# Cross attention: one value product a head, and the sample's scores and outputs in four column strips

**Profile.** The page is one execution under the profiler, slowest core; times in us unless marked ns, Lnnn a source line. Parts: engine busy times, 40 slices in busy tenths (PEclk is TensorE's granted clock), DMA queues, the critical chain, the costliest instruction groups (busy, mean ns, idle before and its releaser), DMA issues.

```text
span 950.0 us, 15092 instructions; the slowest of 8 cores (939.3 to 950.0 us)
## 1 busy us (share of the span) xinstructions
PE 892.0 (94%) x5857; PEld 846.4 (89%) x5857; DVE 539.4 (57%) x951; ACT 390.4 (41%) x714; POOL 517.3 (54%) x312
## 2 busy tenths in 40 slices
PE   3889799999999999999999999988999999999996
PEld 3768799999999999999988999755599899999995
DVE  4889857648548557566584225888413255443335
ACT  5455444353353453443455332054422235334442
POOL 3557386686686776766778543910000044667670
PEclk8999899999999999999999999999999899999998
DMA  8447041231232222312534430459284153767760
GB/s 247 151 133 221 23 133 46 89 128 51 89 111 68 89 76 83 110 58 77 155 105 128 171 101 15 144 168 301 92 267 176 45 194 104 236 221 233 232 202 33
DMA packets 36451, 125.99 MB, mean 133 GB/s; under 512 B 5089, under 2 KB 7649, under 8 KB 35265
## 3 DMA queue, kind: packets, MB, share of 16 engines
q1 hardware_dynamic: 35012, 118.32, 39.3%
q10 hardware_dynamic: 1239, 5.42, 1.7%
q0 software_dynamic: 128, 1.28, 0.5%
HBM read 118.83 MB, written 6.17 MB: 132 GB/s over the span
## 4 chain that ended last, share of the span: by engine, by line
PE 75%; DVE 14%; issue 4%; DMA 4%; ACT 3%; POOL 0%; DVEq 0%; SPq 0%; ACTq 0%
PE ps L585 16%; PE ps L587 15%; PE ps L586 15%; PE ps L918 6%; PE ps L932 6%; PE ps L1052 5%; PE ps L921 3%; DMA pb<-in_prompt_bias 2%; DVE sqt L1550 1%; DVE x L1522 1%; DVE rs L1444 1%; DVE hl L1457 1%; DVE hf L1469 1%; DMA Vc<-in_cache_v 1%; PE ps L895 1%
## 5 line engine op out<-in xcount | busy, mean ns | idle before, releaser
L1888 POOL TENSOR_TENSOR wl<-raw,wh 128x1024 fp32r<-128x1024 f32 (+1 forms) x146 | 334.6, 2307 | 195.3 <-ACT wh L1082 161.0
L1082 ACT CAST wh<-raw 128x1024 fp32r<-128x1024 f32 (+1 forms) x146 | 143.3, 988 | 100.9 <-PE ps L587 56.4
L585 PE MATMUL ps<-hh,wh 128*128 128x300 f32 (+2 forms) x464 | 143.4, 309 | 4.5 <-DVE hf L1512 4.5
L587 PE MATMUL ps<-hl,wh 128*128 128x300 f32 (+2 forms) x464 | 143.4, 309 | 0.0
L586 PE MATMUL ps<-hh,wl 128*128 128x300 f32 (+2 forms) x464 | 143.3, 309 | 0.0
L1888 POOL TENSOR_TENSOR wl<-wsum,wh 128x1024 fp32r<-128x1024 f32 x40 | 99.1, 2488 | 71.5 <-ACT wh L1082 71.5
L585 PE MATMUL ps<-hidh,wh 128*128 128x300 f32 x352 | 107.6, 306 | 1.8 <-DVE x L1522 1.2
L918 PE MATMUL ps<-h,wh 128*128 128x368 f32 x352 | 105.2, 366 | 1.8 <-DVE h L1801 1.8
L587 PE MATMUL ps<-hidl,wh 128*128 128x300 f32 x352 | 105.7, 300 | 0.0
L586 PE MATMUL ps<-hidh,wl 128*128 128x300 f32 x352 | 105.4, 299 | 0.0
L585 PE MATMUL ps<-hsumh,wh 128*128 128x300 f32 x320 | 96.1, 300 | 0.7 <-issue 0.7
(11 more groups left out here) (231 smaller groups left out, 1813.5 us busy)
## 6 DMA issues: line engine op xcount, KB each, us to landing
raw<-in_split SPq DMA_DIRECT2D x146, 512.0 KB, 4.5
whole<-in_whole SPq DMA_DIRECT2D x24, 512.0 KB, 10.0
wd<-in_direct SPq DMA_DIRECT2D x22, 512.0 KB, 5.0
pb<-in_prompt_bias SPq DMA_DIRECT2D x12, 281.2 KB, 8.7
Kc<-in_cache_k SPq DMA_DIRECT2D x4, 640.0 KB, 9.6
Vc<-in_cache_v SPq DMA_DIRECT2D x5, 512.0 KB, 10.5
x<-in_xT SPq DMA_DIRECT2D x4, 600.0 KB, 13.1
perm<-in_conv_places POOLq DMA_DIRECT2D x1, 1249.5 KB, 12.4
```

The costliest lines, as they stand in the source:

```text
L585: pe.matmul(out, w_hi, a_hi, start=first, stop=False, skip_group_check=more)
L587: return pe.matmul(out, w_hi, a_lo, start=False, stop=last, skip_group_check=more)
L1082: act.copy(wh[:, u % SLOTS, ks], src).then_inc(hi_done, 1)
L1888: pool.tensor_tensor(wl[:, u % SLOTS, ks], src, wh[:, u % SLOTS, ks].bitcast(F32), ALU.subtract).then_inc(lo_done, 1)
```

**Starting point.**

| What | Value |
| --- | --- |
| time, median of 3 runs | 951.75 us (950.47 to 1037.21) |
| the profiled execution, its own time | 951.83 us |
| its span on the slowest core (core 7) | 950.0 us; the 8 cores: 939.3 to 950.0 us |
| mean granted TensorE clock of that core | 0.975 |
| busy: PE, PE weight loads, DVE, ACT, POOL | 892.0, 846.4, 539.4, 390.4, 517.3 us |
| chain that ended last | PE 75%, DVE 14%, issue 4%, DMA 4%, ACT 3% |
| DMA | 125.99 MB, mean 133 GB/s |

**Computes.**

```python
N_MEM = 256
N_HEADS_X = 4
HEAD_DIM_X = D_MODEL // N_HEADS_X          # 256

def cross_attend(h, mk, mv, w_cq, w_co):
    B, T, _ = h.shape
    q = (h @ w_cq).reshape(B, T, N_HEADS_X, HEAD_DIM_X)
    s = jnp.einsum('bthe,bmhe->bhtm', q, mk).astype(jnp.float32) * (HEAD_DIM_X ** -0.5)
    p = jax.nn.softmax(s, axis=-1)
    o = jnp.einsum('bhtm,bmhe->bthe', p, mv.astype(jnp.float32)).reshape(B, T, N_HEADS_X * HEAD_DIM_X)
    return o.astype(h.dtype) @ w_co

yp = yp + cross_attend(rmsnorm(yp, xattn_norm[l]), mk, mv, w_cq[l], w_co[l])
ys = ys + cross_attend(rmsnorm(ys, xattn_norm[l]), cache_mem_k[l], cache_mem_v[l], w_cq[l], w_co[l])
```

**Patch.** For the prompt, the transposed probabilities of a head's two halves go to the two halves of one buffer, and one product of 176 columns a channel tile and memory tile takes the place of two of 88. Its output alternates between two PSUM banks, 5 and 3. The first output product comes in step 2, then one in every second step. For the sample, each head has its own strip of 32 columns of the array and 32 PSUM partitions: the scores take 2 products a head with 32 query columns as weights (the sample's 8, the rest unused), the outputs take 2 products a head with the probabilities as weights and 256 columns of values streaming. The outputs then have tokens on the partitions, and are copied to SBUF, transposed twice and copied to `co`. GpSimd's block matrix is gone. Semaphore names of two norms are also merged.

```diff
-    cqblk = cro("cqblk", [P, KT, HX * TS])
-    XT = cro("XT", [P, 2, MT * QROWS])
-    Xc = cro("Xc", [HX * TS, NMEM])
-    XTc = cro("XTc", [P, MT, HX * TS])
+    XT = cro("XT", [P, 2, MT, 2 * QROWS])
+    Xc = cro("Xc", [P, NMEM])
+    XTc = cro("XTc", [P, MT, P])
+    XO = cro("XO", [P, HDX])
+    def strip(i):
+        return slice(STRIP * i, STRIP * (i + 1))
...
         def sample_xscores():
-            pe.wait_ge(S("cqblk"), HX + 1)
             pe.wait_ge(S("cq_out"), KT)
             pe.wait_ge(S("cache_mem_in"), 32)
-            for k in range(KT):
-                mm = pe.matmul(ps[0:XR, 0, 0:NMEM], cqblk[:, k], cK[:, k], start=(k == 0), stop=(k == KT - 1))
+            for e in range(2):
+                for h in range(HX):
+                    mm = pe.matmul(ps[strip(h), 0, 0:NMEM], cq[:, 2 * h + e, 0:STRIP], cK[:, 2 * h + e],
+                                   start=(e == 0), stop=(e == 1))
...
-                mm = pe.transpose(ps[:, 1, m * XR:(m + 1) * XR], Xc[:, m * P:(m + 1) * P], ident[0:XR, 0:XR])
+                mm = pe.transpose(ps[:, 1, m * P:(m + 1) * P], Xc[:, m * P:(m + 1) * P], ident[:])
...
-        def sample_xoutput(half):
+        def sample_xoutput():
             pe.wait_ge(S("xct_out"), 1)
-            for k in range(half * KT // 2, (half + 1) * KT // 2):
-                h = k // 2
-                for m in range(MT):
-                    mm = pe.matmul(ps[:, 2, k * TS:(k + 1) * TS], cV[:, m, k * P:(k + 1) * P],
-                                   XTc[:, m, h * TS:(h + 1) * TS], start=(m == 0), stop=(m == MT - 1))
+            for m in range(MT):
+                for h in range(HX):
+                    mm = pe.matmul(ps[strip(h), 2, 0:HDX], XTc[:, m, strip(h)], cV[:, m, h * HDX:(h + 1) * HDX],
+                                   start=(m == 0), stop=(m == MT - 1))
             mm.then_inc(S("xco_done"), 1)
+
+        def sample_xback():
+            pe.wait_ge(S("xco_rows"), 1)
+            for e in range(2):
+                mm = pe.transpose(ps[:, 0, e * P:(e + 1) * P], XO[:, e * P:(e + 1) * P], ident[:])
+            mm.then_inc(S("xco_turned"), 1)
...
-        def xoutput(n):
-            h, _ = xsteps[n]
-            pe.wait_ge(S("xt_out"), n + 1)
-            if n:
-                pe.wait_ge(S("xo_out"), n)
+        def xoutput(h):
+            pe.wait_ge(S("xt_out"), 2 * h + 2)
+            if h >= 2:
+                pe.wait_ge(S("xo_out"), h - 1)
             for e in range(2):
                 for m in range(MT):
-                    mm = pe.matmul(ps[:, 5, e * QROWS:(e + 1) * QROWS], mv[:, m, h * HDX + e * P:h * HDX + (e + 1) * P],
-                                   XT[:, n % 2, m * QROWS:(m + 1) * QROWS], start=(m == 0), stop=(m == MT - 1))
+                    mm = pe.matmul(ps[:, 5 - 2 * (h % 2), e * NOWN:(e + 1) * NOWN],
+                                   mv[:, m, h * HDX + e * P:h * HDX + (e + 1) * P], XT[:, h % 2, m], start=(m == 0),
+                                   stop=(m == MT - 1))
...
             xturn(n)
-            if n:
-                xoutput(n - 1)
+            if n >= 2 and n % 2 == 0:
+                xoutput(n // 2 - 1)
             if n == 5:
                 sample_xturn()
             if n == 6:
-                sample_xoutput(0)
-        sample_xoutput(1)
-        xoutput(NX - 1)
-        pe.wait_ge(S("xo_out"), NX)
-        pe.wait_ge(S("xco_out"), 1)
+                sample_xoutput()
+        sample_xback()
+        xoutput(HX - 1)
+        pe.wait_ge(S("xo_out"), HX)
+        pe.wait_ge(S("xco_out"), 2)
...
+            if n == 7:
+                act.wait_ge(S("xco_done"), 1)
+                act.copy(XO[:], ps[:, 2, 0:HDX]).then_inc(S("xco_rows"), 1)
...
-        pool.wait_ge(S("so_done"), 1)
-        pool.memset(cqblk[:], 0.0).then_inc(S("cqblk"), 1)
-        pool.wait_ge(S("cqblk"), 1)
-        for h in range(HX):
-            pool.wait_ge(S("cq_out"), 2 * h + 2)
-            pool.tensor_copy(cqblk[:, 2 * h:2 * h + 2, h * TS:(h + 1) * TS], cq[:, 2 * h:2 * h + 2, 0:TS]
-                             ).then_inc(S("cqblk"), 1)
```

More of the change, by code:

```diff
@@ L59 @@
 CHUNK = T1 // 2
+STRIP = 32
 CHUNKS = [(0, CHUNK), (CHUNK, CHUNK)]
@@ L465, in own_norm @@
     def own_norm(name, what, n):
-        return S(f"own_{what}"), NORMS.index(name) * {"sq": KT, "added": KT - 2}.get(what, 1) + n
+        a_chunk = {"sq": KT, "added": KT - 2}.get(what, 1)
+        return S(f"norm_{what}"), (1 + 2 * NC + NORMS.index(name)) * a_chunk + n
     block = ctx.enter_context(nc.Block())
@@ L487, in direct_unit @@
             if d < DSLOTS:
-                sp.wait_ge(S("xo_done"), NX)
-                sp.wait_ge(S("xco_done"), 2)
+                sp.wait_ge(S("xo_done"), HX)
+                sp.wait_ge(S("xco_done"), 1)
             else:
@@ L906, in own_sums @@
             pe.matmul(ps[:, bank, 0:T2], ones[:], sq2[:, (KT - 1) % 4], start=False, stop=True
-                      ).then_inc(S("own_summed"), 1)
+                      ).then_inc(S("norm_summed"), 1)
         def split_tile(name, w, out, src, taken=None):
@@ L943, in _ @@
             project("out", w, mixT, 4)
-        XR = HX * TS
         def queries(w):
@@ L1333, in squares @@
                 act.wait_ge(*own_norm(name, "added", k - 4))
-            act.activation(sq2[:, k % 4] if k else rs2[:], x[:, k, 0:T2], ACT.Square).then_inc(S("own_sq"), 1)
+            act.activation(sq2[:, k % 4] if k else rs2[:], x[:, k, 0:T2], ACT.Square).then_inc(S("norm_sq"), 1)
         def root(name, bank):
@@ L1338, in root @@
             act.activation(rs2[:], ps[:, bank, 0:T2], ACT.Sqrt, bias=eps[:], scale=1.0 / D
-                           ).then_inc(S("own_std"), 1)
+                           ).then_inc(S("norm_std"), 1)
         for k in range(KT):
@@ L1354, in xturned, with xoutputs @@
             act.wait_ge(S("xt_done"), n + 1)
[L1355 to L1359, removed]
             h, t = xsteps[n]
-            act.wait_ge(S("xo_done"), n + 1)
-            act.copy(co[:, 2 * h:2 * h + 2, own_columns(t)], ps[:, 5, 0:2 * QROWS]
+            if h >= 2:
+                act.wait_ge(S("xo_done"), h - 1)
+            act.copy(XT[:, h % 2, :, t * QROWS:(t + 1) * QROWS], ps[:, 4, 0:MT * QROWS]
+                     .rearrange("p (m n) -> p m n", m=MT)).then_inc(S("xt_out"), 1)
+        def xoutputs(h):
+            act.wait_ge(S("xo_done"), h + 1)
+            act.copy(co[:, 2 * h:2 * h + 2, TS:T2], ps[:, 5 - 2 * (h % 2), 0:2 * NOWN]
                      .rearrange("p (e n) -> p e n", e=2)).then_inc(S("xo_out"), 1)
-        XR = HX * TS
         xexp(0)
@@ L1373, in _ @@
                 act.wait_ge(S("xcm_done"), 1)
-                act.activation(Xc[:], ps[0:XR, 0, 0:NMEM], ACT.Exp, bias=sstat[0:XR, 1:2], scale=HDX ** -0.5,
-                               accum_out=sstat[0:XR, 2:3]).then_inc(S("xc_exp"), 1)
+                act.activation(Xc[:], ps[:, 0, 0:NMEM], ACT.Exp, bias=sstat[:, 1:2], scale=HDX ** -0.5,
+                               accum_out=sstat[:, 2:3]).then_inc(S("xc_exp"), 1)
             if n == 6:
                 act.wait_ge(S("xct_done"), 1)
[L1379 to L1384, removed]
+                act.copy(XTc[:], ps[:, 1, 0:MT * P].rearrange("p (m n) -> p m n", m=MT)).then_inc(S("xct_out"), 1)
+            if n == 7:
+                act.wait_ge(S("xco_done"), 1)
+                act.copy(XO[:], ps[:, 2, 0:HDX]).then_inc(S("xco_rows"), 1)
+            if n >= 3 and n % 2:
+                xoutputs((n - 3) // 2)
+        act.wait_ge(S("xco_turned"), 1)
+        for e in range(2):
+            act.copy(co[:, e:KT:2, 0:TS], ps[:, 0, e * P:(e + 1) * P].rearrange("p (h n) -> p h n", h=HX)[:, :, 0:TS]
+                     ).then_inc(S("xco_out"), 1)
+        xoutputs(HX - 1)
         for k in range(KT):
@@ L1780, in own_add @@
                 dve.wait_ge(*own_norm(name, "added", k - 1))
-            dve.tensor_tensor(rs2[:], rs2[:], sq2[:, k % 4], ALU.add).then_inc(S("own_added"), 1)
+            dve.tensor_tensor(rs2[:], rs2[:], sq2[:, k % 4], ALU.add).then_inc(S("norm_added"), 1)
         def residual(name, lo=None):
@@ L1841, in _ @@
                 dve.wait_ge(S("xc_done"), 1)
-                minus_scaled_max(sstat[0:XR, 1:2], sstat[0:XR, 0:1], ps[0:XR, 0, 0:NMEM], "xcm_done")
+                minus_scaled_max(sstat[:, 1:2], sstat[:, 0:1], ps[:, 0, 0:NMEM], "xcm_done")
             if n == 5:
                 dve.wait_ge(S("xc_exp"), 1)
-                inverse(sstat[0:XR, 3:4], sstat[0:XR, 2:3])
-                dve.tensor_scalar(Xc[:], Xc[:], sstat[0:XR, 3:4], None, ALU.mult).then_inc(S("xcp_done"), 1)
+                inverse(sstat[:, 3:4], sstat[:, 2:3])
+                dve.tensor_scalar(Xc[:], Xc[:], sstat[:, 3:4], None, ALU.mult).then_inc(S("xcp_done"), 1)
         residual("co", h2_lo)
```

**Outcome.** Faster: a run takes 1.1% less time than it did.

The changed kernel takes 941.37 us, the median of 4 runs (940.33 to 959.3), against 951.62 us before: a ratio of 0.9893, with a 95% interval of 0.9877 to 0.9909.

A forecast was written before the change was run, and what follows sets the result against it. TensorE was taken to bound the kernel where the change acts. Savings of 2.3, 1.8 and 1.6 us less 1.2 given back make 4.5, plus 1 for the clock: 5.5 saved, 946.2 us, range 941.5 to 950.5.

The forecast's parts named there:

- 1 us for a shorter slow stretch: TensorE's clock in the cross attention: it falls again, but denser products may shorten the slow stretch, adding 1 us saved.
- TensorE bounds the kernel here and savings carry to the end: Query projections to output projection: waits run through TensorE's products nearly without a break, so time saved carries to the end.
- Merging the halves saves 2.3 us: Prompt output products: eight groups of 0.89 become four of 8 instructions at about 0.15, 7.1 to 4.8 us.
- Strips overlap, to half the time (1.8 us for scores, 1.8 for outputs): Sample's scores and outputs: strips overlap, scores 3.57 to 1.8 us, outputs 3.4 to 1.8; 1.8 and 1.6 saved.
- Net of the work: 5.7 - 1.2 = 4.5 us: Cross attention: 5.7 us saved on products, less 1.2 given back to softmax waiting and the turn back; 4.5 net.
- TensorE already sits 1.6 us waiting for the last softmax: Between the last step's scores and the transposes, 747.35 to 748.93: TensorE waits 1.6 us for VectorE's softmaxes.
- The clock falls again, since there is no less waiting: Clock at 0.50 from 755 to 760 us, behind waiting and 8-column products: expected to fall again.
- about 9 saved: Whole kernel: the saving in us were the clock to stay up instead of falling again.
- The strongest way to slower, 954 us: No strip overlap, softmax chain and turn back 3 us or more, 256-column products at double price (+3.4): about 2 us slower.

**Why the prediction was wrong on the size and right on the direction.**

The main cause of the miss is TensorE's clock. The kernel before ran 32 products of the sample that each stream 8 columns, and TensorE's clock fell to half behind them. The prediction said that it would fall to half again, since there was no less waiting, and credited the change with 1 us for a shorter slow stretch. Without these products it did not fall there. From the first query projection product to the last of the output projection, the stretch that the change touches, the slowest core took 69.73 us before and 59.94 after, and the experiments divide these 9.8 us (in them the stretch is taken on cores whose clock stood at 1.00 apart from the fall in question):

- **Clock: 69.73 to 65.05, 4.7 us.** With nothing changed but the width of the sample's output products, 64 streamed columns for 8, the clock stayed at 1.00 and the stretch took 65.05 us. That kernel still had the old 3.57 us of scores, all waits, and as many instructions on TensorE; ScalarE made one small copy more. (On the other seven cores of the kernel before the stretch took 68.11 to 71.39 us, so there the fall cost 3.1 to 6.3.) In reverse, with the change in place and only the 8-column products put back, the clock fell to 0.50 again and the stretch took 64.25 us for 59.94.
- **Strips, turn back included: 65.05 to 60.79, 4.3 us.** With the strips but the prompt's products in halves it took 60.79 us.
- **Merged prompt products: 60.79 to 59.94, 0.85 us.**

Point by point:

- *TensorE bounds the kernel here and savings carry to the end.* Right for the stretch, 9.8 us, and on the slowest core the time from there to the end of the span is within 0.2 us of what it was. But that core had a second short fall of the clock behind the stretch in both kernels. Of the other seven, none had it before and six had it after, and these gave back 1.2 to 2.9 us. The prediction had no term for it.
- *Merging the halves saves 2.3 us.* The work fell by 2.2 us, from 7.1 to 4.9. But it brought 0.85: TensorE now reaches the softmaxes earlier, and idles there for 2.2 us where it idled 0.8 with the halves.
- *Strips overlap, to half the time (1.8 us for scores, 1.8 for outputs).* Right in kind, mis-sized: 16 instructions took 1.00 us each time, for the scores 3.6 times less than the 3.57 that they took in one strip, and 0.8 us less than assumed, twice. "TensorEngine Tiling (Array Packing)" in the Trainium skill, section "Theoretical Speedup", has up to 4 times for four tiles of 32 columns; the trace agrees, with 3.6. Exchanging the order of heads and halves, so that in the program the instructions of one strip follow each other, changed the groups from 1.00 to 1.02 us and the stretch from 59.94 to 59.98: the order was not what mattered.
- *Net of the work: 5.7 - 1.2 = 4.5 us.* Measured at an unbroken clock: 65.05 - 59.94 = 5.1. That it is so near is in part luck, as two errors nearly cancel: the work removed was 7.3 us, not 5.7 (2.2 of prompt products, 2.6 of scores, and 2.5 of outputs, counted from the 64-column products), and what was given back was 2.2, not 1.2 (1.6 of idle time, 0.6 of transposes).
- *TensorE already sits 1.6 us waiting for the last softmax.* A misreading: in that gap of the chain it ran eight value instructions and two transposes of the sample. In its whole cross attention it idled 0.6 us before, and 2.2 after.
- *The clock falls again, since there is no less waiting.* This is the step that failed, and it alone is 3.7 us. Its premise held: TensorE's idle time grew from 0.6 to 2.2 us, and TensorE was busy for 3.98 and 3.79 of 5 us at a clock of 1.00. The inference from it did not. Before, the clock fell in a window in which TensorE was busy for all of 5 us. The prediction named "this waiting and the 8-column products" as what came ahead of the fall and kept only the first when it asked what would remain. It had given "about 9 saved" for a clock that stays up.
- *The strongest way to slower, 954 us: strips that do not overlap and 256-column products at double price.* Neither condition occurred. The sum was also off: with 2.3 saved, 3 given back and 3.4 for the slow products, the kernel would be slower by 4.1 us, at about 956.

1.5 us of the 11.5 between the two profiled spans lie ahead of anything that the change touches: the slowest core began the cross attention's query projections at 711.23 us before and at 709.74 after. The medians, 10.25 us apart, are the better measure.

What is not shown: between 8 and 64 streamed columns no other width was tried, and whether the 8-column products would pull the clock down without the softmax waits in front of them was not tried either; on two cores of the kernel before the fall came less than 1 us after the first of them. Nor is it shown why the second fall, behind the output projection, comes on more cores of the changed kernel.

**What to carry to other kernels.**

A run of products that load 128 columns of weights to stream a few columns looks like full work in the busy shares, and can cost more through the clock than it takes itself: here 32 instructions of 0.107 us each, 3.4 us in all, cost another 4.7 us, 1.6 of them in their own second half and 3.1 in the products beside and behind them. Where the granted clock falls, list all that TensorE did ahead of it, the streamed widths first, and ask for each item whether the change removes it; swap the operands so that the long side streams, or, to find out, widen the stream with columns that nobody reads. Work removed beside a softmax chain counts only until the wait for that chain shows: of 2.2 us here, 0.85.

**What the runs showed of the hardware.**

- The granted clock fell from 1.00 to 0.50 (the 1.2 GHz level) behind TensorE work without a gap: busy 5.00 of 5.00 us in the window in which it fell on core 7, the slowest. Ahead of the fall were instructions that stream 8 columns under 128 columns of weights: with 64 streamed columns instead, and the rest as it was, it stayed at 1.00. "TensorE: Matmul & The Clock Gate" in the Trainium skill, section "HAM oscillation — how this bites in real kernels", puts such falls down to idle gaps; here 2.2 us of idle time went with a clock that stayed up and 0.6 with the fall, and the measurement decides.
- Idle time ahead of a fall occurs too: behind the output projection TensorE waited about 1.5 and 0.3 us on every core of both kernels, and the clock fell to 0.50 there on one core of eight before and on seven of eight after, for 3.4 or 6.8 us, which made the rest of the kernel 1.2 to 2.9 us longer than where it stayed up.
- Four strips of 32 columns ran 16 instructions, each streaming 256 columns, in 1.00 us, 0.06 us apart on average, against 0.22 apart in one strip; also with the four instructions of a strip in a row in the program (1.02 us).
- An instruction with 128 columns of weights went out every 0.107 us with 8 streamed columns (1.72/16) and every 0.111 with 64 (1.77/16) or 88 (0.89/8): up to there the width was nearly free.
- On the chip of the experiments the clock stood at a third level, 0.81, for long stretches. The same page of the Trainium skill, section "Part 1: The HAM clock gate (the "warmup" mystery)", has this level, 13/16, as a limit on a whole die once three of its cores run dense products. The level agrees; "whole die" does not: while cores 2 and 3 of the kernel with 64-column products stood at 1.00 between 710 and 800 us, cores 0 and 1 stood at 0.81.
